# First attention: the mix of a head's two probability maps, one VectorE operation, becomes a scaling on VectorE and an addition on GpSimd

**Profile.** The page is one execution under the profiler, slowest core; times in us unless marked ns, Lnnn a source line. Parts: engine busy times, 40 slices in busy tenths (PEclk is TensorE's granted clock), DMA queues, the critical chain, the costliest instruction groups (busy, mean ns, idle before and its releaser), DMA issues. The chain is left out here.

```text
span 2591.1 us, 32802 instructions
## 1 busy us (share of the span) xinstructions
PE 2338.0 (90%) x12865; PEld 1387.0 (54%) x12865; DVE 1247.2 (48%) x2520; ACT 569.8 (22%) x1353; POOL 171.2 (7%) x269
## 2 busy tenths in 40 slices
PE   7999998989987777799998997888699999999999
PEld 4456666455543333445656553333345775888444
DVE  3377788754222222466665222222346653545665
ACT  4000487211100000115541110000122562111000
POOL 0000000002111111000001121111100000000000
PEclk9999999999999999999998999999999999999999
DMA  9774600449999999814019999999840212232643
GB/s 308 266 274 146 257 2 1 182 182 393 425 426 425 426 425 426 326 69 149 2 65 380 424 424 426 424 425 425 357 154 0 78 59 64 66 98 66 220 168 130
DMA packets 133381, 619.47 MB, mean 239 GB/s; under 512 B 21248, under 2 KB 48296, under 8 KB 103528
## 3 DMA queue, kind: packets, MB, share of 16 engines
q1 hardware_dynamic: 122664, 596.30, 57.9%
q0 software_dynamic: 10560, 21.01, 2.1%
HBM read 600.40 MB, written 30.47 MB: 243 GB/s over the span
## 5 line engine op out<-in xcount | busy, mean ns | idle before, releaser
L2428 PE MATMUL moe_gate<-moe_wg,moe_xg_t 128*64 128x256 f32 x1984 | 238.0, 390 | 51.5 <-DMA moe_wg<-in_moe_w_gate 50.0
L2428 PE MATMUL moe_up<-moe_wu,moe_xg_t 128*64 128x256 f32 x1984 | 237.8, 390 | 43.8 <-DMA moe_wu<-in_moe_w_up 43.8
L2474 PE MATMUL moe_down<-moe_wd,moe_hid_t 128*64 128x512 f32 x1024 | 233.8, 598 | 45.6 <-DMA moe_wd<-in_moe_w_down 33.6
L2428 PEld LDWEIGHTS moe_gate<-moe_wg,moe_xg_t 128*64 128x64 f32 x1984 | 145.7, 134 | 161.1 <-DMA moe_wg<-in_moe_w_gate 84.3
L2428 PEld LDWEIGHTS moe_up<-moe_wu,moe_xg_t 128*64 128x64 f32 x1984 | 145.7, 134 | 131.7 <-DMA moe_wu<-in_moe_w_up 62.9
L3957 PE MATMUL mlp_acc<-m_h,mlp_w 128*128 128x256 f32 x896 | 194.3, 379 | 2.7 <-PEq L132 0.9
L2659 DVE COPY moe_y<-moe_down 128x512 f32<-128x512 f32 x62 | 42.9, 692 | 308.2 <-PE moe_down L2474 308.2
L3957 PEld LDWEIGHTS mlp_acc<-m_h,mlp_w 128*128 128x128 f32 x896 | 169.9, 190 | 27.0 <-issue 4.0
L2474 PEld LDWEIGHTS moe_down<-moe_wd,moe_hid_t 128*64 128x64 f32 x1024 | 73.0, 136 | 162.3 <-issue 121.9
L2522 ACT ACTIVATE moe_sig<-moe_gate 128x256 f32<-128x256 f32 x64 | 24.5, 383 | 537.4 <-PE moe_gate L2428 537.4
L2646 DVE TENSOR_SCALAR moe_sig<-moe_sig 128x256 f32<-128x256 f32 x62 | 18.2, 294 | 257.7 <-ACT moe_sig L2522 253.6
(11 more groups left out here) (614 smaller groups left out, 3713.2 us busy)
## 6 DMA issues: line engine op xcount, KB each, us to landing
moe_wg<-in_moe_w_gate SPq DMA_DIRECT2D x64, 2048.0 KB, 42.4
moe_wu<-in_moe_w_up SPq DMA_DIRECT2D x64, 2048.0 KB, 42.2
moe_wd<-in_moe_w_down SPq DMA_DIRECT2D x64, 2048.0 KB, 42.5
qkv_mod_w<-in_mod_w SPq DMA_DIRECT2D x42, 1024.0 KB, 6.2
mlp_w<-in_w_down SPq DMA_DIRECT2D x44, 512.0 KB, 5.7
mlp_w<-in_w_up SPq DMA_DIRECT2D x16, 1024.0 KB, 7.9
qkv_w<-in_a_w_qkv SPq DMA_DIRECT2D x12, 1024.0 KB, 9.9
m_h<-in_w_down SPq DMA_DIRECT2D x20, 512.0 KB, 6.3
```

The source lines that it names most:

```text
L2428: mm = nc.tensor.matmul(acc[b][halves[f], 0:HF], x_t[:, k, c, :], w[:, c, k, :].rearrange("p (q f j) -> p f q j", f=2, j=2)[:, f], start=( ...
L2474: mm = nc.tensor.matmul(down[b][halves[c], :], hid_t[:, k, h, :], wd[z][:, 2 * h + k, c * NCHUNK:(c + 1) * NCHUNK], start=(k, h) == (0, 0) ...
```

**Old kernel.**

| What | Value |
|---|---|
| time, median of 3 runs | 2593.53 us (2592.98 to 2594.72) |
| span of the profiled execution | 2591.1 us |
| the attention's 48 units in it | first exponential at 288.1 us, last output read at 453.0 us |
| its 40 us from 330 to 370 us | PE busy 36.98, DVE 33.15, ACT 32.87, POOL 0.00 us |
| granted TensorE clock in them | 1.00 of full speed |
| mixing, L1086, on VectorE | 32 of 128x768, mean 1019 ns; 16 of 128x256, mean 485 ns |
| waits of TensorE for the mixing | 1.3 us in all before weight loads, 0.5 us before matmuls |

**Task.**

```python
def _diff_attend(q, k, v, lam):
    s = jnp.einsum('bqhmd,bkhmd->bhmqk', q, k).astype(jnp.float32) / math.sqrt(q.shape[-1])
    p = jax.nn.softmax(s, axis=-1)
    a = p[:, :, 0] - lam * p[:, :, 1]
    return jnp.einsum('bhqk,bkhd->bqhd', a.astype(v.dtype), v)

def _diff_mixer(h, hc, w_qkv, w_o, lam_vecs, subln_g, lam_init, cos, sin, need_ctx):
    ...
    y = out_proj(_sweep_queries(lambda qb: _diff_attend(qb, k_all, v_all, lam), q))
    ...
    return y, out_proj(_diff_attend(qc, kc, vc, lam))
```

**Change tried.** VectorE multiplies the second map by the factor in place, and GpSimd adds it to the first map; the addition is what now signals `combined`, for which TensorE's `turn_a`, ScalarE's exponential four units later and VectorE two units later wait.

```diff
         @block.gpsimd
         def _(pool):
             nc.gpsimd.memset(zeros[:], 0.0).then_inc(s["zeroed"], 1)
+            for g in range(n):
+                width = keys(g) * P
+                a, b = prob[:, g % 3, 0, 0:width], prob[:, g % 3, 1, 0:width]
+                pool.wait_ge(s["exped"], 2 * g + 2)
+                pool.wait_ge(s["second_scaled"], g + 1)
+                nc.gpsimd.tensor_tensor(a, a, b, ALU.add).then_inc(s["combined"], 1)
...
-            def combine(g):
-
-                width = keys(g) * P
+            def scale_second(g):
+
                 mix = ratio[:, g % 2:g % 2 + 1]
                 dve.wait_ge(s["exped"], 2 * g + 2)
...
-                a, b = prob[:, g % 3, 0, 0:width], prob[:, g % 3, 1, 0:width]
-                nc.vector.scalar_tensor_tensor(a, b, mix, a, ALU.mult, ALU.add).then_inc(
-                    s["combined"], 1)
+                b = prob[:, g % 3, 1, 0:keys(g) * P]
+                nc.vector.tensor_scalar(b, b, mix, None, ALU.mult).then_inc(s["second_scaled"], 1)
...
             for g in range(n):
-                combine(g)
+                scale_second(g)
```

More of the change, by code:

```diff
@@ L942, in diff_attention @@
         out = ph.ps("out", [P, NCHUNK])
-        names = ("rows_in zeroed cleared lam_exp lam_done scored part_scored part_maxed maxed exped combined turned_a turned_b read_a read_b "
+        names = ("second_scaled rows_in zeroed cleared lam_exp lam_done scored part_scored part_maxed maxed exped combined turned_a turned_b read_a read_b "
                  "weighed out_read step gain_in squared")
```

**Effect.** The edit hardly moved the run time (+0.39%).

The changed kernel takes 2603.85 us (median of 4 runs, 2602.3 to 2604.88), the kernel before, beside it, 2593.26 us. That is 10.6 us more: a ratio of 1.0039, with a 95% interval of 1.0027 to 1.0051. The profiled execution spans 2601.8 us, 10.7 us more than the one before.

What follows compares the result with a forecast made beforehand. No engine is full; TensorE's fixed order and hops between engines set the attention's pace. VectorE's relief adds next to nothing, the late mix 16 x 0.55 = 9 us, giving 2602 us, range 2594 to 2613 us.

Steps and rivals of the forecast that it cites:

- a mix 2.5 us after VectorE starts on it, and a TensorE wait of 0.45 to 0.55 us: Attention, first long mix: ready 2.5 us after VectorE starts, not 1.02 us; TensorE stands still some 0.45 to 0.55 us.
- the delay stays in the period: Attention's period of three units: ScalarE's copy and the next exponential, maximum and scores follow the late transposes, adding 16 x 0.55 = 9 us.
- the second long unit and the short ones have slack: Attention: the other long mix would be ready by 359.0 us, ahead of its transposes at 359.54 us; short ones have more slack.
- VectorE is freed of some 16 us, and next to none of it shows: Attention, VectorE: scaling instead of mixing frees 0.40 us per long unit, 0.19 us per short; VectorE already waits every period.
- VectorE's order paces the period, 2587 us: Attention: GpSimd's addition hides in slack, 0.40 us come back in each of 16 periods; faster by over 0.2% had chance 0.07.

**Why the prediction was right.**

**The cause is a late mix for one unit in three.** The added time comes from the first long unit of each period of three: its mix is ready later than TensorE's fixed order wants it. With the mix made by VectorE in one operation as before and only its signal passed on later, by a 1.42 us memset on GpSimd, the kernel took 2601.98 us, 8.8 us over the 2593.15 us of the kernel before. The change itself cost 10.6 us. With that one unit mixed by VectorE again, and the other two of each three still added by GpSimd, it took 2593.66 us.

**Forecast: a mix 2.5 us after VectorE starts on it, and a TensorE wait of 0.45 to 0.55 us.** Held. The addition of 768 columns took 1.81 us, the scaling 0.62 us, the hop 0.14 us, 2.57 us in all. Of the 1.8 us forecast for the addition only 1.6 us came from a row, by the width of a copy; the 0.2 us for its second input were an estimate that fell right. TensorE's matmuls waited 0.36 us and their weight loads 0.55 us; the transposes started 0.53 us later against VectorE's start on the mix than in the kernel before, and the copy behind them 0.58 us later. The page "GPSIMD Engine Reference" of the Trainium skill, section 3.1, measured a two-input addition of 2048 columns at 1.96 times VectorE's time. The traces agree nearly: 1808 ns on GpSimd, and 959 ns on VectorE in a kernel that made the same split but added on VectorE, both at 128x768, a ratio of 1.89.

**Forecast: the delay stays in the period.** Held. The period went from 9.89 to 10.47 us, so 16 x 0.58 = 9.3 us of the measured 10.6 us; 16 x 0.55 = 9 us were forecast. The other 1.3 us are what is left of larger differences of both signs at the stage's ends, which the forecast did not have. From the first exponential to the first output read the stage takes 13.0 us before and 303.0 - 288.4 = 14.6 us after. There TensorE's matmuls stood still 2.08 us for GpSimd with nothing else to do, and from 300 to 305 us the granted clock was 0.64, where it had been 1.00. At the other end the lower clock moved from the projection behind the attention (0.66 from 455 to 460 us) into the attention's last outputs (0.66 from 460 to 465 us): twelve matmuls of these took 2.77 us instead of 1.50 us, and the projection's first sixteen 7.13 us instead of 8.83 us. Why the lower clock moved was not tested.

**Forecast: the second long unit and the short ones have slack.** Held. The second long addition ended at 354.26 us and its transposes started at 354.75 us without a wait. A kernel that sends only the second long and the short units through GpSimd is as fast as the one before within noise (2593.66 against 2593.15 us).

**Forecast: VectorE is freed of some 16 us, and next to none of it shows.** The first half missed. The scalings gave back 14.8 us (a short one took 354 ns; the 294 ns forecast came from a row in which VectorE adds a constant, where here it multiplies by a factor of each partition's own), but VectorE's busy time rose by 1.5 us, from 1247.2 to 1248.7 us. Its ratio, an operation on one element per partition that makes the factor of the second map, took 1.07 us instead of 0.22 us while GpSimd's addition was under way: 13.8 us in all. Another 1.5 us is one integer operation of 128x8 behind the last unit, held up by the last addition; the last 1 us is not assigned. I had not looked for that. The conclusion held nevertheless, by the reason given with the forecast: VectorE has gaps. After the hold-up it still waited 1.18 us for ScalarE. With GpSimd adding into a buffer nobody reads, the ratio held up by 0.56 us per period and the mix on time, the kernel took 2595.12 us, a ratio of 1.0006 (0.9996 to 1.0015).

**Rival: VectorE's order paces the period, 2587 us.** It fell. With a third of the mixes back on VectorE and the ratio undisturbed, VectorE was busy 31.04 instead of 33.15 of 40 us, and the time stayed. VectorE does begin to cost when it gets busier: with the split mix made wholly on VectorE, 21.1 us more of its busy time, the kernel took 2597.37 us, 4.2 us more.

**What to carry to other kernels.**

Before work is moved to an idle engine, compare when the result is ready with when its consumer takes it, unit by unit: here a long mix was ready 1.55 us later (2.57 us after VectorE's start on it instead of 1.02 us). Two units in three had the slack for their lateness; the first long one had 1.08 us (its mix ended at 355.44 us in the kernel before, its transposes started at 356.52 us), and some 0.5 us came back in each of 16 periods. The busy time taken from an engine that already waits was worth nothing here, so a lighter VectorE could not pay for it. And count what the moved operation does to the engine that it leaves: 14.8 us were taken off VectorE and 13.8 us came back as hold-ups.

**What the runs showed of the hardware.**

- An addition on GpSimd holds up some of VectorE's operations until it ends. The ratio (a scalar_tensor_tensor of 128x1) took 1.07 us instead of 0.22 us and ended 0.02 us after GpSimd did; the reciprocal just ahead of it, with one input, took its usual 0.16 us under the same addition. The page "GPSIMD Engine Reference" of the Trainium skill, section 1, says that the two engines share their SBUF interfaces, with contention for VectorE instructions that have two SBUF inputs or run in a 2-port mode. These two operations agree with it. One input alone does not spare an operation: behind the last unit of the changed kernel an integer operation of 128x8 took 1.66 us instead of 0.17 us and ended 0.03 us after the addition:

```profile
457.19 1.81 POOL L973 TENSOR_TENSOR dif_prob<-dif_prob 128x768 f32<-128x768 f32 x1 [0.81 <-DVE dif_prob L1091]
457.37 1.66 DVE L1099 TENSOR_SCALAR dif_root<-dif_root 128x8 int32<-128x8 int32 x1
```

- The contention did not slow GpSimd measurably: its addition took 1808 ns here and 1806 ns in the kernel in which the ratio never fell under it.
- A memset on GpSimd, which reads nothing, left the ratio at 0.22 us, but not an integer shift of VectorE with eight elements per partition, which ended with it (timeline of the kernel in which GpSimd only passed the signal on after a memset):

```profile
454.76 1.42 POOL L973 MEMSET dif_spare<- 128x1584 f32 x1 [0.35 <-DVE dif_prob L1092]
454.82 1.39 DVE L1100 TENSOR_SCALAR dif_root<-dif_ss 128x8 int32<-128x8 int32 x1
```

  The same operation takes 0.17 us in the kernel before. It is one instance, off the path that sets the end, and why a memset holds it was not tried.
- TensorE's granted clock fell early in the attention in both kernels, and stayed down longer in the changed one. From 295 to 300 us it was 0.66 before and 0.67 after, and eight matmuls of scores took 2.93 us in both, where they take 1.56 us later on: the lower of the two levels, 1.2 instead of 2.4 GHz. From 300 to 305 us it was 1.00 before and still 0.64 after. TensorE was busy 4.14 of the first 5 us before and 2.92 us after, when its matmuls had stood still 2.08 us for GpSimd.
